# Four banks for the second mixer's input, bias tables behind the convolution, gather 0 ahead of the sizes, norms' products tile by tile

## The edit

Products by tokens: the last two chunks of a stage are taken together, first for token tile 0, then for tile 1, so that tile 0's sums are done ahead of tile 1's. The residual sums of a tile move into the norm behind them, whose order becomes residual 0, inverse 0, residual 1, scaled 0, inverse 1, scaled 1; one split piece of a stage is made at the start of the next stage instead. The convolution's bias products use banks 6 and 7; those of the compressed table (30 in the code) run after the convolution's output products. In the expert stages gather 0 comes ahead of the products for the sizes, and the first half of expert 0's up product ahead of gather 1. The mixer "nsa" puts its second pair of input products in banks 0 and 1 and splits a further piece ahead of its wait for small tensors.

```diff
+            end = c0 + n_chunks
+            steps = [[c] for c in range(c0, end)]
+            if end == chunks:
+                steps[-2:] = [[end - 2, end - 1]]
+            for step in steps:
+                taken = []
...
                 for tt in range(NT):
+                    for c, (wh, wl, k) in zip(step, taken):
+                        lh, ll = lhs(c)
...
+        def rms_dve(dve, name, residual):
...
+            residual(0)
+            inverse(0)
+            residual(1)
+            scaled(0)
+            inverse(1)
+            scaled(1)
...
             for tt in range(NT):
+                if residual is not None:
+                    residual(tt)
...
-            pe.wait_ge(*tables_in["tables"])
-            for a in range(2):
-                pe.wait_ge(*act_done["conv", "b", a])
-                pe.matmul(ps[a][0:NH, 0:384], rel[:, :], tables[:, 384 * a:384 * a + 384], start=True, stop=True).then_inc(*mm_done.up(("bias", a)))
-            pe.wait_ge(*act_done["conv", "b", 2])
-            def compressed_bias(tt):
-                for c in range(NCMP):
-                    at = 768 + c * S + tt * P
-                    m = pe.matmul(ps[2][:, (tt * NCMP + c) * NH:(tt * NCMP + c) * NH + NH], tables[:, at:at + P], rel[:, :], start=True, stop=True)
-                return m
-
-            compressed_bias(0)
             pe.wait_ge(*params_in["params"])
             pe.wait_ge(*rest_in["consts"])
             conv_sums(pe, ("conv", "sum"), cv_gc, 4, [vec_done["conv", "ap", 2], vec_done["conv", "taps"], act_done["conv", "taps"]])
-            compressed_bias(1).then_inc(*mm_done.up(("bias", 2)))
+            pe.wait_ge(*tables_in["tables"])
+            pe.wait_ge(*act_done["conv", "sig", 3])
+            for a in range(2):
+                pe.matmul(ps[6 + a][0:NH, 0:384], rel[:, :], tables[:, 384 * a:384 * a + 384], start=True, stop=True).then_inc(*mm_done.up(("bias", a)))
             conv_sums(pe, ("conv", "squares"), cv_sq, 5, [vec_done["conv", "ap", 3], act_done["conv", "sq"]])
             by_tokens(pe, ("conv", "out"), lambda c: (cv_yh[:, c, :], cv_yl[:, c, :]), 8, [0, 1, 2, 3], 8,
-                      ready=lambda c: {0: [vec_done["conv", "ya lo"], vec_done["bias", 2], act_done["conv", "b", 3]], 4: [vec_done["conv", "yb lo"]]}.get(c, []))
+                      ready=lambda c: {0: [vec_done["conv", "ya lo"], *(act_done["conv", "b", i] for i in range(4))], 4: [vec_done["conv", "yb lo"]]}.get(c, []))
+
+        def bias_pe(pe):
+
+            pe.wait_ge(*vec_done["bias", 1])
+            for tt in range(NT):
+                for c in range(NCMP):
+                    at = 768 + c * S + tt * P
+                    m = pe.matmul(ps[7][:, (tt * NCMP + c) * NH:(tt * NCMP + c) * NH + NH], tables[:, at:at + P], rel[:, :], start=True, stop=True)
+            m.then_inc(*mm_done.up(("bias", 2)))
+
+        def bias_dve(dve):
+            dve.wait_ge(*mm_done["bias", 2])
+            dve.tensor_copy(btab[:, :, :, :].rearrange("p a b c -> p (a b c)"), ps[7][:, 0:NT * NCMP * NH]).then_inc(*vec_done.up(("bias", 2)))
...
             pe.matmul(rk[:, NE:64], before, M[:, 1, :], start=False, stop=True).then_inc(*mm_done.up((L, "ranks")))
-            for tt in range(NT):
-                pe.matmul(sz, ones, M[:, tt, :], start=(tt == 0), stop=(tt == 1))
-            for tt in range(NT):
-                m = pe.matmul(szT, M[:, tt, :], ones, start=(tt == 0), stop=(tt == 1))
-            m.then_inc(*mm_done.up((L, "sizes")))
-
             def gather(e_):
...
             gather(0)
+            for tt in range(NT):
+                pe.matmul(sz, ones, M[:, tt, :], start=(tt == 0), stop=(tt == 1))
+            for tt in range(NT):
+                m = pe.matmul(szT, M[:, tt, :], ones, start=(tt == 0), stop=(tt == 1))
+            m.then_inc(*mm_done.up((L, "sizes")))
             turn_x(0)
+            up(0, 0)
+            gather(1)
             for n in range(NE + 1):
-                if n + 1 < NE:
-                    gather(n + 1)
-                if n < NE:
+                if 0 < n < NE:
+                    if n + 1 < NE:
+                        gather(n + 1)
                     up(n, 0)
...
+        KVC_BANKS = ((2, 3), (0, 1))
...
-                by_channels(pe, ("nsa", "kvc", j), 2, (2, 3), [vec_done["nsa", "kvc", 0, 3]] if j else [])
+                by_channels(pe, ("nsa", "kvc", j), 2, KVC_BANKS[j])
...
             stage_begins(act, act_done, "nsa")
+            take_act(act, 1)
...
-                    act.activation(v[0:HD, g, :], ps[2 + g // 2][HD * (g % 2):HD * (g % 2) + HD, 0:S], ACT.Copy).then_inc(*act_done.up(("nsa", "kvc", j, g)))
+                    act.activation(v[0:HD, g, :], ps[KVC_BANKS[j][g // 2]][HD * (g % 2):HD * (g % 2) + HD, 0:S], ACT.Copy).then_inc(*act_done.up(("nsa", "kvc", j, g)))
...
             n_softmax.act(act, weighed)
-            take_act(act, 8)
+            take_act(act, 7)
```

More of the change, by code:

```diff
@@ new lines, in by_tokens @@
+            end = c0 + n_chunks
[4 more added lines that the diff above has]
+                taken = []
+                for c in step:
+                    taken.append(next_piece(pe, feed_pe[0]))
+                    if ready:
+                        for event in ready(c):
+                            pe.wait_ge(*event)
+                for tt in range(NT):
+                    for c, (wh, wl, k) in zip(step, taken):
+                        lh, ll = lhs(c)
+                        for l, w, first, last in ((lh, wl, True, False), (lh, wh, False, False), (ll, wh, False, True)):
+                            for h in range(2):
+                                i = 2 * tt + h
+                                m = pe.matmul(ps[banks[i]][:, :], l[:, tt * P:tt * P + P], w[:, h * 512:h * 512 + 512],
+                                              start=c == 0 and first, stop=c == chunks - 1 and last)
+                                events = []
+                                if last and c == chunks - 1:
+                                    events.append((name, i))
+                                if last and i == 3:
+                                    events.append(("piece", k))
+                                    events.append((name, "chunk", c))
+                                if events:
+                                    m.then_inc(*mm_done.up(*events))
@@ L527, in small_product_act, with residual_dve @@
             act.activation(dst[0:2 * n, :], ps[bank][0:2 * n, :], ACT.Copy).then_inc(*act_done.up((name, "both")))
-        def residual_dve(dve, name, acc, scale, dst, banks=(0, 1, 2, 3)):
-            for tt in range(NT):
[L533 to L537, removed]
+        def residual_dve(dve, name, acc, scale, dst, tt):
+            for h in range(2):
+                i, sl = 2 * tt + h, slice(h * 512, h * 512 + 512)
+                dve.wait_ge(*mm_done[acc, i])
+                dve.scalar_tensor_tensor(dst[:, tt, sl], X[:, tt, sl], float(scale), ps[i][:, :], ALU.mult, ALU.add).then_inc(
+                    *vec_done.up((name, "half", i), (name, "tile", tt)))
         def rows_pool(pool, name, *vectors, after=None):
@@ L547, in in_R, with layer_norm_dve @@
             return lambda tt: ([vec_done[src, "tile", tt]], [R[:, tt, h * 512:h * 512 + 512] for h in range(2)])
-        def layer_norm_dve(dve, name, src):
+        def layer_norm_dve(dve, name, src, residual=None):
             def normalise(tt):
@@ L601, in rms_act, with inverse, scaled @@
                     act.activation(R[:, tt, sl], X[:, tt, sl], ACT.Square, accum_out=nst[:, tt, h:h + 1]).then_inc(*act_done.up((name, "squares", tt)))
-            for tt in range(NT):
                 act.wait_ge(*vec_done[name, "mean", tt])
                 act.activation(nrs[:, tt:tt + 1], nrs[:, tt:tt + 1], ACT.Sqrt, scale=1.0 / D).then_inc(*act_done.up((name, "root", tt)))
-        def rms_dve(dve, name):
-            for tt in range(NT):
+        def rms_dve(dve, name, residual):
+            def inverse(tt):
                 dve.wait_ge(*act_done[name, "squares", tt])
                 dve.tensor_scalar(nrs[:, tt:tt + 1], nst[:, tt, 0:1], nst[:, tt, 1:2], D * RMS_EPS, ALU.add, ALU.add).then_inc(*vec_done.up((name, "mean", tt)))
-            for tt in range(NT):
                 dve.wait_ge(*act_done[name, "root", tt])
                 dve.reciprocal(nrs[:, tt:tt + 1], nrs[:, tt:tt + 1]).then_inc(*vec_done.up((name, "inverse", tt)))
+            def scaled(tt):
                 dve.wait_ge(*vec_done[name, "inverse", tt])
@@ L832, in conv_dve @@
                     dve.wait_ge(*mm_done["conv", "diag", 30])
-                dve.tensor_copy(cv_tvs[:, a, :], ps[a][0:NH, 0:384]).then_inc(*vec_done.up(("bias", a)))
+                dve.tensor_copy(cv_tvs[:, a, :], ps[6 + a][0:NH, 0:384]).then_inc(*vec_done.up(("bias", a)))
             dve.wait_ge(*act_done["conv", "ya hi"])
@@ L836, in conv_dve @@
             take_dve(dve, 1)
-            dve.wait_ge(*mm_done["bias", 2])
```

(60 more changed lines are left out.)

## What the kernel has to compute

```python
def first_block(x):                       # post-norm, h = layer_norm(ALPHA*h + f(h))
    h = ln(ALPHA * x + conv_mixers(x))            # "conv"
    h = ln(ALPHA * h + hierarchical_moe(h))       # "moe0"
    h = ln(ALPHA * h + stick_breaking_attention(h))   # "stick"
    return ln(ALPHA * h + hierarchical_moe(h))    # "moe1"

def second_block(h, p):                   # pre-norm
    for i in range(2):
        h = h + mix(_rms(h, norm_mix[i]))         # i = 0: "ab", i = 1: "nsa"
        h = h + _swiglu(_rms(h, norm_ffn[i]), w_gate[i], w_up[i], w_down[i])
        gate = sigmoid(_rms(h, norm_ple[i]) @ w_ple_gate[i])
        h = h + gate * (p[i] @ w_ple_proj[i])
    return h
```

## Where the time went without the edit

| | us |
|---|---|
| median of 3 runs | 2081.43 |
| profiled execution, its own time | 2078.99 |
| its span in the trace | 2077.2 |
| TensorE matmul busy | 1690.8 (81%) |
| VectorE busy | 794.5 (38%) |
| ScalarE busy | 635.1 (31%) |
| mean granted clock | 0.888 of full speed |

### One profiled run, no edit

The page is one execution under the profiler, slowest core; times in us unless marked ns, Lnnn a source line. Parts: engine busy times, 40 slices in busy tenths (PEclk is TensorE's granted clock), DMA queues, the critical chain, the costliest instruction groups (busy, mean ns, idle before and its releaser), DMA issues.

```text
span 2077.2 us, 35002 instructions
## 1 busy us (share of the span) xinstructions
PE 1690.8 (81%) x14842; PEld 1208.0 (58%) x14842; DVE 794.5 (38%) x1684; ACT 635.1 (31%) x1182; POOL 38.7 (2%) x68
## 2 busy tenths in 40 slices
PE   7979777677777988777667775988998798989997
PEld 7955333333337764333333334868997687589995
DVE  5953101111115563210111105665555545755555
ACT  4431001000013541100000103564444444744443
POOL 0000000000000000000000000010000100100000
PEclk9879888888888998988888877999999897999999
DMA  8287999999995358999999996544554542245550
GB/s 295 82 319 308 418 419 419 416 419 418 419 419 188 116 203 323 416 419 419 416 419 419 418 420 223 195 126 156 186 185 159 148 174 76 52 162 183 184 182 26
DMA packets 84839, 568.04 MB, mean 273 GB/s; under 512 B 9439, under 2 KB 13791, under 8 KB 18079
## 3 DMA queue, kind: packets, MB, share of 16 engines
q1 hardware_dynamic: 79888, 549.63, 67.2%
q0 software_dynamic: 4784, 16.04, 3.0%
HBM read 564.54 MB, written 1.10 MB: 272 GB/s over the span
## 4 chain that ended last, share of the span: by engine, by line
PE 54%; DMA 34%; DVE 7%; ACT 4%; issue 2%; POOL 0%; DVEq 0%; SPq 0%; ACTq 0%; POOLq 0%
DMA ring<-in_expert_w_down 21%; PE ps L427 12%; DMA ring<-in_expert_w_up 10%; PE ps L928 6%; PE ps L448 6%; PE ps L449 6%; PE ps L450 6%; PE ps L471 6%; PE ps L912 2%; PE ps L493 1%; PE ps L935 1%; DMA ring<-in_w_in_ab 1%; DMA ring<-in_odd_w_qk 1%; ACT whi L376 1%; DVE wlo L382 1%
## 5 line engine op out<-in xcount | busy, mean ns | idle before, releaser
L382 DVE TENSOR_TENSOR wlo<-ring,whi 128x1024 fp32r<-128x1024 f32 x272 | 330.9, 1224 | 330.9 <-ACT whi L376 330.6
L928 PE MATMUL ps<-ring,arena 128*32 128x256 f32 x3904 | 300.3, 437 | 144.7 <-DMA ring<-in_expert_w_down 53.0
L376 ACT ACTIVATE whi<-ring 128x1024 fp32r<-128x1024 f32 x272 | 286.6, 1058 | 379.2 <-PE ps L450 202.6
L448 PE MATMUL ps<-XHL,wlo 128*128 128x256 f32 x1024 | 295.3, 288 | 18.9 <-DVE arena L1990 7.9
L449 PE MATMUL ps<-XHL,whi 128*128 128x256 f32 x1024 | 293.5, 287 | 0.0
L450 PE MATMUL ps<-XHL,whi 128*128 128x256 f32 x1024 | 293.3, 286 | 0.0
L928 PEld LDWEIGHTS ps<-ring,arena 128*32 128x32 f32 x3904 | 121.4, 121 | 291.5 <-issue 97.3
L448 PEld LDWEIGHTS ps<-XHL,wlo 128*128 128x128 f32 x1024 | 200.4, 196 | 21.8 <-issue 10.8
L1291 DVE COPY arena<-ps 128x256 f32<-128x256 f32 x64 | 27.1, 424 | 468.3 <-PE ps L928 468.3
L449 PEld LDWEIGHTS ps<-XHL,whi 128*128 128x128 f32 x1024 | 200.4, 196 | 0.8
L450 PEld LDWEIGHTS ps<-XHL,whi 128*128 128x128 f32 x1024 | 200.3, 196 | 0.0
(11 more groups left out here) (327 smaller groups left out, 1945.1 us busy)
## 6 DMA issues: line engine op xcount, KB each, us to landing
ring<-in_expert_w_up SPq DMA_DIRECT2D x148, 1024.0 KB, 20.4
ring<-in_expert_w_down SPq DMA_DIRECT2D x96, 1024.0 KB, 21.1
arena<-in_expert_w_up SPq DMA_DIRECT2D x60, 1024.0 KB, 20.4
R<-in_expert_w_up SPq DMA_DIRECT2D x38, 1024.0 KB, 20.5
arena<-in_expert_w_down SPq DMA_DIRECT2D x24, 1024.0 KB, 20.5
ring<-in_w_ffn_gate SPq DMA_DIRECT2D x22, 1024.0 KB, 4.8
ring<-in_w_ffn_up SPq DMA_DIRECT2D x22, 1024.0 KB, 4.8
ring<-in_w_ffn_down SPq DMA_DIRECT2D x22, 1024.0 KB, 5.0
```

The lines of the kernel that those rows point to most:

```text
L376: act.activation(hi, src, ACT.Copy).then_inc(*w_hi.up(k))
L382: dve.tensor_tensor(lo, src, hi.bitcast(F32), ALU.subtract).then_inc(*w_lo.up(k))
L448: pe.matmul(o, wl[:, c, cs_], XH[:, x, :], start=(x == 0), stop=False)
L928: m = pe.matmul(dst[WIN * j:WIN * j + WIN, :], x, w[:, 256 * j:256 * j + 256], start=first, stop=last)
```

## Measured

About level: a run takes 0.2% less time than it did.

After the change the kernel takes 2075.17 us (median of 20 runs, 2069.74 to 2080.52) against 2077.34 us (20 runs, 2073.18 to 2085.46); the ratio of its runs to those of before is 0.998, interval 0.9971 to 0.9989. The medians are 2.2 us apart, the ratio says 4.2 us. It is faster, by a sixth to a third of the 12.3 us that were forecast. The forecast started from 2081.43 us, the median of three runs; over 20 runs the kernel before is 4.1 us faster than that. Counted from 2077.34 the same forecast is 2065 us, with a range of 2057 to 2074, so that 2075.17 lies inside the range as written (2061 to 2078) owes to the start and not to the change. The profiled execution took 2075.87 us, its span is 2074.1 us.

What follows compares the result with a forecast made beforehand. Both expert stages were taken as bound by weight loads, the stretches behind them by TensorE and each norm's short chain. Sum: +8 - 3.3 - 9.5 - 6 - 1.5 = -12.3, so 2069 us, range 2061 to 2078.

Steps and rivals of the forecast that it cites:

- The table behind the convolution delays 15 loads and costs 8 us: First expert stage: 15 loads wait for the table, refill ends at 174.5 instead of 166.7 us, swallowing other gains; 8 us lost.
- The second expert stage gains 3.3 us: Second expert stage: gather 1 (1.93 us) leaves the path to expert 0's first product, the norm gives 1.4; 3.3 us gained.
- Four norms give 6 us: Norms: tile by tile, scaled tile 1 ends 4.6 us behind the last product instead of 6.1; four give 6 us.
- The norm behind the per-layer input and the last residual give 1.5 us: Norm behind the per-layer input, bound by VectorE, and the last residual: 1.5 us gained together.
- "nsa" gives 9.5 us: Mixer "nsa": TensorE's 7.88 us wait for banks ends, q product starts near 1661 instead of 1671.0 us; 9.5 us gained.

## Looking back

### Why the prediction was wrong

The main cause of the measured outcome: two real gains, the four banks of the mixer "nsa" (2080.73 us without them against 2075.17, and 8.2 us of its trace) and the shorter norms (2079.37 us with the old order), are nearly cancelled. Against them stand the loads that wait for the bias table (2070.27 us with the table back in its place), products that run at half the granted clock where they didn't before, at the second expert stage's start (3.7 us more for its first 144) and behind a norm (1.6 us), and the pairing of the last chunks, which holds up the engine that needs the split buffers next (2071.47 us with one pairing and one norm's order undone). The direction was right; the size, 12.3 us forecast and 2.2 to 4.2 measured, was not. By the two profiles, whose ends are 3.1 us apart:

| step | forecast, us | by the profiles, us |
|---|---|---|
| up to the end of the first expert stage: convolution, norm, late loads | +8 | +6.5 |
| mixer "stick" | 0 | +1.7 |
| second expert stage, with its norm | -3.3 | +1.5 |
| second block without "nsa": its norms and what follows them | -7.5 | -4.4 |
| "nsa" from its first product on | -9.5 | -8.4 |

The largest miss is the second expert stage: a gain was forecast and a loss came, 4.8 us apart.

With 82 products that nobody reads put into TensorE's idle stretches the kernel took 2067.24 us, 7.9 less by medians and 5.6 by the ratios. That is more than the change had lost to the clock. In the traces those losses are at most some 4 us (2.6 in the second expert stage, 1.6 behind the norm of the first dense product), and over the whole profile the mean granted clock was not lower after the change (0.891, before 0.888): what changed is which products stand in the slow stretches. The kernel before was not run with such products.

- *The table behind the convolution delays 15 loads and costs 8 us.* The mechanism is as said, the size about twice too large. The table was done at 134.4 us (forecast near 137), the arena's loads went at 134.5 instead of 105.8, and the first load behind the 15 landed at 181.4 us instead of 171.7. But the step took the loads of before to run without a pause from 166.7 us on. They didn't: from 192 to 200 us they were at 258 GB/s, while after the change they run through, and from the 60th MB on the loads are 3.8 us late.

```profile
192.00:200.00 8.00, 8.00 (x128) 4.57 (x124) 3.49 (x14) 1.04 (x3) 0.00 (x0) 1.00 0.75 258
```
```profile
192.00:200.00 8.00, 7.22 (x114) 3.74 (x106) 2.53 (x11) 1.16 (x4) 0.00 (x0) 1.00 1.02 420
```

  Against the same kernel with the table early they are 7.0 us late, since the rest of the change had put the stream 3.2 us ahead. By the stage's end this profile lost 2.7 us more, 1.7 of them as a half clock fell on one of its last groups of 32 products: 3.64 us instead of 1.93. In three other traces with the same code up to there the stage ended only 2.1 to 3.0 us late.
- *The second expert stage gains 3.3 us.* This step failed. The norm gave its 1.2 us (gap 12.2 instead of 13.4), but from its first product on the stage took 476.1 us instead of 473.5. In four traces with this norm and this stage's code, that of the change among them, it took 475.8 to 478.5 us, and its first 144 products 27.4 to 27.8 us where they had taken 23.9. The up product of expert 0 ran at a granted clock of 0.50, the lower of the two levels (1.2 GHz), in 3.64 us, before at 1.00 in 1.91. With products that nobody reads in TensorE's idle stretches the clock was 1.00 throughout, the 144 took 20.8 us, and the stage 472.3. The kernel before had slow stretches there too, so of these 6.8 us only 3.7 are lost by the change. Besides, the products that count each expert's tokens (the sizes) now stand for 2.0 us between gathering expert 0's rows and turning them, while gathering expert 1's rows, which left the path, had taken 1.07 us there behind a wait of 0.65; the forecast priced it at 1.93, its time at half clock in the first expert stage, and put nothing down for what came onto the path. With the old order of these products the 144 took 26.6 us, so the order is about 1 of the 3.7 us. What that order is worth in time stays open: 2076.46 us without it, 1.3 above by medians and 4 by the ratios, at the edge of the scatter.
- *Four norms give 6 us.* The norms themselves gave more, 1.9 to 2.1 us each (from the last product ahead to the first behind 7.0 to 7.3 us instead of 9.1), but this holds only to the first product behind. In the first dense product (ffn0) the first 48 products took 7.40 us instead of 5.83, at the half clock, and with TensorE kept busy 5.83 again. At both per-layer inputs the whole stage takes 29.1 us instead of 27.5. There the clock is not the floor: at full clock it was 28.9 and 28.8. In the first of them TensorE then waited 1.11 us for the third split piece, which was moved out of the norm and comes behind ScalarE's wait for the per-layer input. Only the norm ahead of the second dense product (ffn1) kept its whole gain, 2.1 us.
- *The norm behind the per-layer input and the last residual give 1.5 us.* Wrong sign for the first: 13.0 instead of 12.2 us. With both tiles' sums ahead of the norm again it was 12.4, as VectorE no longer waits for ScalarE's squares and root between the tiles; with the last chunks of the products ahead also one after the other it was 11.1, as the split buffers come free sooner and VectorE's sums start 1.5 us before the last product's end. What the last residual gave wasn't measured by itself.
- *"nsa" gives 9.5 us.* It gave 8.2 in its first stretch, up to the q product, and 8.4 over the stage; in time 5.6 by medians, 7.9 by the ratios. One wait was moved, not ended: the last split piece of the second product still comes behind the small tensors' DMA, 1.74 us.
- *Not seen at all*: pairing the last chunks acts in every product by tokens, also in the value product of the second mixer, which no norm follows. VectorE's copies out of it start 1.4 us later against its end, and that mixer takes 130.1 to 131.6 us instead of 128.7, with that one product unpaired 129.2.

That TensorE's clock falls when it stands idle is what the Trainium skill says too ("TensorE: Matmul & The Clock Gate", section "HAM oscillation — how this bites in real kernels"), and by that products that keep it busy had to help; the runs agree, 7.9 us by medians and 5.6 by the ratios.

What stays open: the single parts, undone one at a time, sum to more than the change itself (by medians 5.6 + 4.2 + 1.3 - 4.9 = 6.2 us, by the ratios 16.5, against 2.2 and 4.2). Each comparison has some 2 to 3 us of scatter, the moved split piece was never undone alone, and each part shifts where the half clock falls, which may be why they don't add. The ratio intervals of the kernel with the table back (0.9951 to 0.9982) and of the one with two places back (0.9958 to 0.9983) overlap that of the change (0.9971 to 0.9989), so the size in time of these two losses is known only roughly; their waits stand in the traces.

### What to carry to other kernels

Before work is moved behind a stage, ask which DMA queue waits for its end: loads that are sent in one order all wait for the last user of the first slot, and moving small products (12.1 us where they stood, 8.3 us behind the stage) cost 7 us of weight stream. A shorter norm counts only if what follows starts as fast as before; look at the granted clock of the first products behind it, and at the split or copy that they need next, before adding its gain. A helper that is changed for one caller changes all: list the callers, and look at what each one's successor waits for.

### What the hardware showed

- After the change the granted clock was 0.50 from 779.7 to 810.5 us in one piece, though TensorE worked in much of it (6.86 of 8 us busy between 800 and 808); 30 added products in that stage kept it at 1.00, and with 24 more around the norms ahead of ffn0, ple0 and ffn1 no stretch at 0.50 stood there either.
- Work that nobody reads made the kernel faster: 82 products (two overlapping instructions of 0.38 us each), 2067.24 against 2075.17 us.
- The same code reached the same point 3.4 us apart in two profiles (end of ple0 at 1643.8 and 1640.4), with different stretches at 0.50: single profiles of such a kernel tell a step of 2 us only where the rows of its cause are seen.
